# Moving the tail transposes ahead of the down projection in a routed mixture of experts

### What does this kernel compute?

```python
# 4096 tokens, D_MODEL 1024, 4 groups x 8 experts, D_EXPERT 512; each token goes to 2 experts of one group
eid = expert_id.reshape(n_asg)          # 8192 assignments
order = jnp.argsort(eid)                # tokens sorted by expert
...
def expert_block(args):
    xb, e = args
    return (jax.nn.silu(xb @ w_g[e]) * (xb @ w_u[e])) @ w_d[e]
...
y = ybuf.reshape(n_blocks * MOE_BLK, D_MODEL)[dest] * gate_s[:, None].astype(xt.dtype)
return jax.ops.segment_sum(y, tok_s, num_segments=n_tok)
```

### Which lines change?

Four moves, no new work. On PE, `turn_tail(xg_more, ...)` of `tail` goes from behind `down` to ahead of the waits for `down` and of `down` itself, right behind the up product. On ACT the copy of psE to tT_hi goes from the end of `tail` to just behind the tail's Silu, ahead of the copy of y. On DVE the forming of tT_lo goes from the end of `tail` to just behind the tail's product, ahead of the copy of y. `big`, `close`, POOL and SP stay as they are.

```diff
@@ tensor: tail
             pe.wait_ge(prod_s, parts(e + 1, t))
             tail_times(psB, up_ps, "up")
+            turn_tail(xg_more, more_of(e, t) + 1)
             pe.wait_ge(lo_s["down"], CHUNKS * (e + 1))
             pe.wait_ge(aT_lo_s, parts(e + 1, t))
             down(2 * e + t, 0)
-            turn_tail(xg_more, more_of(e, t) + 1)
@@ scalar: tail
             s_.activation(act_of_tail[:], psA[:, 0:KE * TAIL], ACT.Silu, scale=inverse(p, "gate")).then_inc(silu_s, 1)
+            turn_tail(turned(e, t) + 2)
             act.wait_ge(added, emptied(2 * e + t))
             copy_y(2 * e + t, 0, listed(e, t))
             act.wait_ge(prod_s, parts(e + 1, t) + 1)
             act.wait_ge(y_ps, 2 * parts(e, t) + 2)
             s_.activation(aT_hi[:, :, 0:TAIL], act_of_tail[:].rearrange("p (k c) -> p k c", k=KE), ACT.Copy).then_inc(aT_hi_s, 1)
-            turn_tail(turned(e, t) + 2)
```

### What does the profiler show before the change?

One profiled execution on the slowest core, in us unless ns is written; L12 is line 12 of the kernel. 1 busy time (PEld: TensorE's weight loads), 2 busy tenths in 40 slices (PEclk: granted clock), 3 DMA queues, 4 the chain that ended last, 5 costly groups with the idle time before them and its releaser, 6 DMA issues.

```text
span 2732.4 us, 59777 instructions
## 1 busy us (share of the span) xinstructions
PE 2560.0 (94%) x19448; PEld 1798.7 (66%) x19449; DVE 1758.0 (64%) x3619; ACT 1606.5 (59%) x2613; POOL 887.5 (32%) x915
## 2 busy tenths in 40 slices
PE   5899999999999999998499999999999999999987
PEld 2345555555555555554488888788888787888875
DVE  5677777777777777777545466556646554546633
ACT  7655555655555655554556577567757554657743
POOL 1123222233222233222233334334433333334432
PEclk9899999999999999999799999999999999999999
DMA  9376666666666666666856677577767675677742
GB/s 315 77 169 155 157 159 149 163 167 154 157 157 151 165 166 151 159 157 139 294 155 206 209 253 248 180 245 223 246 210 255 184 230 154 192 223 252 250 104 48
DMA packets 551307, 507.25 MB, mean 186 GB/s; under 512 B 413803, under 2 KB 413964, under 8 KB 550236
## 3 DMA queue, kind: packets, MB, share of 16 engines
q1 hardware_dynamic: 517372, 405.56, 51.0%
q0 software_dynamic: 33744, 100.60, 15.0%
q10 hardware_dynamic: 144, 0.52, 0.0%
HBM read 322.09 MB, written 87.36 MB: 150 GB/s over the span
## 4 chain that ended last, share of the span: by engine, by line
PE 68%; DMA 16%; issue 6%; POOL 3%; DVE 3%; ACT 2%; POOLq 1%; SPq 1%; DVEq 0%; ACTq 0%
PE psG L611 11%; PE psE L611 6%; PE psF L611 6%; PE psD L611 5%; PE psC L611 5%; DMA out_rows<-y,scatter_rows 5%; PE psG L1929 4%; PE psH L1929 4%; PE psA L1891 4%; PE psB L1891 4%; PE psC L1891 4%; PE psD L1891 4%; PE psH L611 3%; DMA xg_more<-hn_rows,tail_more 3%; DMA tail_more<-slot_table 3%
## 5 line engine op out<-in xcount | busy, mean ns | idle before, releaser
L611 PE MATMUL psG<-wi_all,both_xT 128*128 128x512 f16 x1536 | 345.9, 381 | 4.7 <-DVE qsq L1402 4.7
L611 PEld LDWEIGHTS psG<-wi_all,both_xT 128*128 128x128 f16 x1536 | 148.6, 98 | 181.6 <-issue 10.1
L2022 ACT ACTIVATE unread<-wi_all 128x4096 fp8e4<-128x4096 f32 x62 | 223.6, 3606 | 0.0
L872 ACT ACTIVATE prob<-prob,soft,s_stat 128x256 f32<-128x256 f32 x256 | 150.5, 589 | 99.9 <-DVE soft L1295 99.9
L2169 DVE TENSOR_SCALAR y<-psH,pending 128x512 f32<-128x512 f32 x79 | 59.3, 751 | 201.1 <-PE psH L1929 197.8
L611 PE MATMUL psE<-wo_all,both_mT 128*128 128x512 f16 x768 | 179.5, 384 | 2.8 <-DMA both_mT<-prob 2.8
L611 PE MATMUL psF<-wo_all,both_mT 128*128 128x512 f16 x768 | 176.2, 379 | 0.0
L2032 ACT ACTIVATE y<-psG,pending 128x512 f32<-128x512 f32 x79 | 54.4, 689 | 205.4 <-PE psG L1929 205.4
L2155 DVE SCALAR_TENSOR_TENSOR gate_lo<-wi_all,own,gate_hi 128x2048 f16<-128x2048 f32 x64 | 150.1, 2347 | 38.5 <-ACT gate_hi L2026 38.5
L1828 POOL DMA_INDIRECT out_rows<-y,scatter_rows x79 | 147.1, 1862 | 76.8 <-POOL scatter_rows L1825 69.8
L2155 DVE SCALAR_TENSOR_TENSOR up_lo<-wi_all,own,up_hi 128x2048 f16<-128x2048 f32 x64 | 147.6, 2348 | 36.4 <-issue 34.5
(11 more groups left out here) (405 smaller groups left out, 7416.5 us busy)
## 6 DMA issues: line engine op xcount, KB each, us to landing
wi_all<-in_w_gate SPq DMA_DIRECT2D x32, 2048.0 KB
wi_all<-in_w_up SPq DMA_DIRECT2D x32, 2048.0 KB, 11.5
wi_all<-in_w_down SPq DMA_DIRECT2D x32, 2048.0 KB
um<-u_rows SPq DMA_DIRECT2D x64, 256.0 KB, 2.7
out_rows<-h SPq DMA_DIRECT2D x32, 512.0 KB, 2.9
xt<-in_x SPq DMA_DIRECT2D x31, 512.0 KB, 3.7
xres<-in_x SPq DMA_DIRECT2D x31, 512.0 KB, 4.7
hn_rows<-xres SPq DMA_DIRECT2D x31, 512.0 KB, 2.9
```

The source lines that it names most:

```text
L611: m = nc.tensor.matmul(ps, left[:, l, k, :], weights.half(r, k, n, width), start=(k == opens and j == 0), stop=(k == closes and j == 2))
L872: s.activation(prob[:, hd, :], prob[:, hd, :], ACT.Exp, bias=ntop[:, hd:hd + 1], scale=inv_s, accum_out=psum_[:, hd:hd + 1]).then_inc(p_sb ...
L2022: s_.activation(unread[:].bitcast(mybir.dt.float8e4), w, ACT.Abs, accum_out=sums(p, n), saturate=False).then_inc(summed, 1)
```

### What were the times without the change?

| | |
|---|---|
| median of 3 runs | 2736.94 us |
| profiled execution | 2733.98 us |
| its span, first to last instruction | 2732.4 us |
| PE busy | 2560.0 us, 94% |
| DVE busy | 1758.0 us, 64% |
| ACT busy | 1606.5 us, 59% |
| POOL busy | 887.5 us, 32% |
| mean granted TensorE clock | 0.973 of full |

### What did the forecast say?

PE was taken as the bound, busy 2560.0 of 2732.4 us. Terms 57 + 20 − 3 + 10 = +84 us on 2733.98 gave 2818 us, forecast as 2820 us (chance 0.67), range 2778 to 2848.

### Faster or slower?

The edit cost 2.8% of the run time.

The changed kernel takes 2810.82 us (median of 4 runs, 2808.14 to 2812.12) against 2735.46 us before (4 runs). The ratio is 1.0275 with a 95% interval of 1.0257 to 1.0293: slower by 75 us. The forecast was 2820 us with a range of 2778 to 2848. The profiled execution of the changed kernel took 2801.74 us, some 9 us less than its timed runs; its span is 67.7 us longer than that of before.

The account below looks back on a forecast made before the run.

Parts of the forecast that it names:

- The wait moves ahead of down: On PE, the tail's wait for xg_first rows loses down as cover: 13 × (21.3 − 16.9) = +57 us.
- The psE copy is hidden: ACT's copy and DVE's subtraction lie beside down, removing PE's wait for tT_lo in `close`: 1.76 us gained per tail.
- cost nothing by themselves: On ACT and DVE, the earlier tT_hi copy and tT_lo forming delay nothing behind them: no cost.
- The clock: On PE, 4.8 us at the low clock behind each resumption after waiting, 2.4 us lost; ends 1.7 and 3.4 us.
- POOL comes later: POOL's scatter and xg_first gather come later in tails following a tail; rows land 37.1 us in: +20 us.
- The two tails that did not wait: Tails of experts 0 and 30, which had not waited for rows: −3 us and +10 us.
- (E): Rival, worse: POOL falls behind further through tails 19 to 24, or low clock lasts longer: 2860 us; chance 0.07.
- (A): Rival: waits laid bare ahead of down, but POOL does not come later: +60 us, 2795 us; chance 0.13.
- (B): Rival: PE's clock stays full behind the longer wait: +50 us, 2785 us; chance 0.08.
- (C): Rival: tail rows land by up product's end, 2655 us; new order wins before about 31 us into an expert; chance 0.03.
- (D): Rival: no difference; PE gets back in `close` what it loses ahead of down; chance 0.02.

Follow-up runs that it names:

- own counts: Changed kernel with separate semaphores for the xg_more and xg_first gathers, PE's tail transposes waiting for xg_more alone: 2667.26 us, 0.9759 of before.
- the place between the halves: Changed kernel, shared count, with the tail's transposes between the two halves of down on PE: 2766.72 us; with separate semaphores too, 2648.69 us.
- the filled kernel: Changed kernel plus 28 unread matmuls into psE in each tail, between up product and the wait for rows: 2798.39 us, 1.0253 of before.
- the new order with its own count: Changed kernel, transposes ahead of down, with separate semaphores for the xg_more and xg_first gathers: 2667.26 us, 0.9759 of before.
- run 19: Not a follow-up run: "the run 19 to 24" means the consecutive experts 19 to 24, each with a tail; it has no measured time of its own.
- the old order with its own count: Kernel before, transposes behind down, with separate semaphores for the xg_more and xg_first gathers: 2686.17 us, 0.9830 of before.

### Why was the prediction right?

*The wait moves ahead of down* was forecast as 13 × (21.3 − 16.9) = +57 us. Measured from landing to the next expert: 21.04 us against 16.91, over 13 tails +53.6 us. The mechanism is shown by the own counts (144 us less with PE's waits alone changed) and by the place between the halves.

*The psE copy is hidden* held in full: 26.3 us of waits became none, and the move on PE alone brought them back as 32.6. That the moves on ACT and DVE "cost nothing by themselves" holds only beside PE's move; without it they cost 18 us.

*The clock* was put at 2.4 us behind each resumption; it was 2.2 us (21.04 − 18.85), from full-clock tails of the filled kernel. The Trainium skill (TensorE: Matmul & The Clock Gate, "HAM oscillation — how this bites in real kernels") says that a burst behind a DMA wait starts at the low clock. The trace agrees in the changed kernel: 0.50 at the transposes behind 8.59 us of waiting. Short waits did it seldom: of the 13 of the new order with its own count, 1.8 us at most, 12 left the clock full. The clock's net part in the 75 us is small, because the tails before lost nearly as much: 14.4 instead of 12.7 us behind a wait of 1.76 us. Set against full-clock tails (15.15 us from landing to the next expert before, 18.85 after), the 15 tails lost some 24 us before and 32 us after. Full clock throughout would save these 32 us of 2811, and not win back the 75.

*POOL comes later* was the term that was mis-sized: +20 us forecast, +11 us measured. The mechanism is there (the landing in the 7 experts that follow a tail and waited before moves from 34.5 to 36.1 us on average, expert 11's from 34.6 to 35.7; those not behind a tail change by −1.5 us in all). The forecast took 37.1. I had carried over the 14.0 us from the tail's scatter to the next one as POOL's own work. It is 12.2 us now, and the scatter came 2.3 us into the expert instead of 3.9. In expert 2 of before POOL did not wait for PE in these 14.0 us; two of its small copies were longer. Its copies and a DVE operation beside each, before:

```profile
1476.63 2.87 POOL L1850 COPY pending<-tail_now 128x2 int32<-128x2 int32 x1
1477.13 2.35 DVE L2155 SCALAR_TENSOR_TENSOR gate_lo<-wi_all,own,gate_hi 128x2048 f16<-128x2048 f32 x1 [1.14 <-ACT gate_hi L2026]
...
1486.19 2.35 DVE L2155 SCALAR_TENSOR_TENSOR gate_lo<-wi_all,own,gate_hi 128x2048 f16<-128x2048 f32 x1
...
1486.96 1.62 POOL L1825 COPY scatter_rows<-pending 128x1 int32<-128x1 int32 x1
```

The same in the changed kernel:

```profile
1485.58 2.38 DVE L2155 SCALAR_TENSOR_TENSOR gate_lo<-wi_all,own,gate_hi 128x2048 f16<-128x2048 f32 x1 [1.14 <-ACT gate_hi L2026]
...
1486.72 1.28 POOL L1850 COPY pending<-tail_now 128x2 int32<-128x2 int32 x1
...
1496.70 0.19 POOL L1825 COPY scatter_rows<-pending 128x1 int32<-128x1 int32 x1
```

The two copies take 3.0 us less (4.49 and 1.47 us), and the list and the gather between them 1.2 us more. Each of the three long copies ends within 0.05 us of the end of the DVE operation beside it, and the short one has none beside it; no run tests this on its own. In nine other tails of before POOL did stand still ahead of that copy, for 1.2 to 5.1 us, until DVE had copied y, so until `close`'s down on PE was done; in the changed kernel it does so in none. In expert 1 of before:

```profile
1435.67 1.98 POOL L1825 COPY scatter_rows<-pending 128x1 int32<-128x1 int32 x1 [1.20 <-DVE y L2169]
```

*The two tails that did not wait*: expert 0 gave 3.3 us, forecast 3. Expert 30 lost 8.2 us, forecast 10; its rows landed 34.5 us in rather than 37.3 (the forecast's delay of 4.8 us has no working; it was 2.0). The last expert's 2.3 us, of the clock and a longer wait, were not forecast.

Sum of the measured terms: 53.6 + 11.0 − 3.3 + 8.2 = 69.5 us in the tail experts, against 84 forecast; of the 14.5 us between them POOL's term is 9. The medians differ by 75 us, which is nearer to the forecast than the profile is; that much of the closeness of 2811 to 2820 is luck. Of the forecast's small sums two are off: the low end comes to 2779 us rather than 2778, and (E) to 2864 us rather than 2860.

Of what the profile was to show: 14 waits of 122.4 us in all (forecast 95 to 130), no wait for tT_lo, 56.4 to 57.9 us for an expert with a tail behind another (forecast 58), 34.9 us for those without a tail.

*The rivals.* (A) POOL not later: not so, but it lay halfway. (B) full clock: fallen, 0.50 to 0.58. (C) the rows in time: not so with the shared count, in 14 of 15 tails. With its own count it is what happens: xg_more lands by 30 us at the latest, and the new order wins by 19 us, as the 31 us of that rival would have it. (D) and (E): no other wait on PE took it up, and the expert times in the run 19 to 24 stay at 56.4 to 57.9 us and do not grow.

What stays open is which tails lose the clock, and what POOL's later order costs by itself, since its +11 us are read from landings and no run moves POOL alone. The moves on ACT and DVE alone cost 18 us by their medians and 13 us by the profiles. A version that leaves out the transposes where no next tail follows wasn't tried.

### What carries over to other kernels?

Before an operation with a wait is moved ahead of work, ask what the wait's last arrival is, not what the operation reads: here a count shared by two gathers made the transposes wait for the one they never read, and 5.5 us of matmuls had been its cover. Splitting the count was worth 48 us in the old order and 144 us in the new one, and it turned the new order from a loss of 75 us into a gain of 19. Where an operation has a wait ahead of it and a release behind it, try it in the middle of the independent work, so that one half covers the arrival and the other the release. Here, with own counts, that was the best of three places: 0.970 of before, against 0.976 ahead of down and 0.983 behind it.

### What did the runs show of the hardware?

The clock did not need a long wait to fall: behind idle stretches of 2.5 us in the last expert and 2.8 us in the filled kernel it was 0.68 and 0.61 of full over the next 12 matmuls, while 1.2 us in the filled kernel's expert 1 left it at 1.00. Length alone does not decide: of the filled kernel's tails some with 2.2 to 2.4 us of idleness kept the full time of 18.8 to 18.9 us from landing to the next expert, and expert 21 with 2.0 us did not (20.4 us). And in expert 2 of before a wait of 0.74 us, 0.68 us of transposes and a wait of 1.76 us were followed by 0.54, while expert 20 of before, with 0.72, 0.68 and 1.75 us of the same, kept 1.00 (the second stretch of the earlier trace rows). In the old order with its own count, where only the 1.76 us are left, seven tails lost the clock and eight did not. So these runs show that such short stretches can cost the clock, and not when.
